# First attention of a two-block transformer kernel: where a group's output is read out of PSUM in the queues of ScalarE and VectorE

## The diff under test

On ScalarE the readout of a group's output moves behind the exponential of the same iteration; on VectorE it moves behind the least and the probabilities of the same iteration. Instructions, their sizes and their semaphores stay as they are.

```diff
@@ ScalarE
             for t in range(MIX_ITEMS + 6):
                 if 0 <= t - 4 < MIX_ITEMS:
                     hi(t - 4)
+                if 0 <= t - 1 < MIX_ITEMS:
+                    exp(t - 1)
                 if t % 8 == 5 and t > 8:
                     output(t // 8 - 1)
-                if 0 <= t - 1 < MIX_ITEMS:
-                    exp(t - 1)
                 g = t // 8 + 1
@@ VectorE
             for t in range(MIX_ITEMS + 6):
                 if 0 <= t - 4 < MIX_ITEMS:
                     lo(t - 4)
-                if t % 8 == 5 and t > 8:
-                    output(t // 8 - 1)
                 if t < MIX_ITEMS:
                     least(t)
                 if 0 <= t - 2 < MIX_ITEMS:
                     probs(t - 2)
+                if t % 8 == 5 and t > 8:
+                    output(t // 8 - 1)
                 g = t // 8 + 1
```

## The computation

```python
def dilated_attention(q, k, v):          # forgetting_attention: a causal softmax with a bias c_i - c_j instead
    ...
        for window, dil in DSWA_CONFIGS:
            idx = t[:, None] - dil * jnp.arange(window // dil + 1)[None, :]
            ...
            s = jnp.einsum("bhqd,bhqnd->bhqn", qs, kg)
            scores.append(jnp.where(idx >= 0, s, NEG_INF))
        ...
            e = jnp.exp(s - m)
            num = num + jnp.einsum("bhqn,bhqnd->bhqd", e, vg)
            den = den + e.sum(axis=-1, keepdims=True)
        return num / den

def first_block(x, mem, ...):
        ...
        yb = dilated_mixer(pb, cos, sin)
        yc = forgetting_mixer(pc, b_forget[l])
        yd = pool_mixer(pd, w_pool[l], pool_scale[l])
        h = h + jnp.concatenate([ya, yb, yc, yd], axis=-1) @ w_out[l]
        h = h + memory_cross_attention(rms_norm(h, g_xa[l]), rms_norm(mem, g_mem[l]), ...)
```

## Where the time went without the edit

| | before |
|---|---|
| median of 3 runs | 1937.41 us (1936.75 to 1939.24) |
| the profiled execution's own time | 1936.9 us |
| its span | 1935.1 us |
| TensorE matmuls (PE) busy | 1889.6 us, 98% |
| VectorE (DVE) busy | 1082.7 us, 56% |
| ScalarE (ACT) busy | 770.7 us, 40% |
| GpSimd (POOL) busy | 261.3 us, 14% |
| chain that ended last | PE 90%, DVE 5%, ACT 2%, issue 1%, POOL 1%, DMA 1% |

### Profiler output for the unedited kernel

One profiled execution on the slowest core, in us unless ns is written; L12 is line 12 of the kernel. 1 busy time (PEld: TensorE's weight loads), 2 busy tenths in 40 slices (PEclk: granted clock), 3 DMA queues, 4 the chain that ended last, 5 costly groups with the idle time before them and its releaser, 6 DMA issues.

```text
span 1935.1 us, 25117 instructions
## 1 busy us (share of the span) xinstructions
PE 1889.6 (98%) x8882; PEld 1551.4 (80%) x8882; DVE 1082.7 (56%) x1558; ACT 770.7 (40%) x1181; POOL 261.3 (14%) x206
## 2 busy tenths in 40 slices
PE   8999999899999999999999999999999999999998
PEld 6877778788788888888888888888787888888886
DVE  5867876577767524656644442254766564444323
ACT  4226654354554413453433332144556443223212
POOL 4702330020000001200100000022544020000001
PEclk9998999999999999998999999999997999999998
DMA  5232222122223332222323233332111132332322
GB/s 177 95 102 67 98 88 88 44 88 98 87 98 98 120 98 92 93 87 66 98 91 101 90 98 97 98 108 92 61 55 34 44 98 98 98 98 96 99 96 78
DMA packets 63861, 174.48 MB, mean 90 GB/s; under 512 B 5428, under 2 KB 26036, under 8 KB 63672
## 3 DMA queue, kind: packets, MB, share of 16 engines
q1 hardware_dynamic: 62448, 169.50, 26.9%
q10 hardware_dynamic: 1016, 2.92, 0.5%
q0 software_dynamic: 336, 1.25, 0.2%
HBM read 171.54 MB, written 2.10 MB: 90 GB/s over the span
## 4 chain that ended last, share of the span: by engine, by line
PE 90%; DVE 5%; ACT 2%; issue 1%; POOL 1%; DMA 1%; SPq 0%; POOLq 0%; DVEq 0%; ACTq 0%
PE ps L444 29%; PE ps L446 28%; PE ps L445 28%; DVE w_lo L1601 1%; PE ps L946 1%; POOL square_sum L2351 1%; DMA w_raw<-in_weights 1%; DVE at_e L2235 1%; PE ps L957 1%; ACT w_hi L1052 1%; DVE at_e L2219 1%; PE ps L648 0%; DVE at_e L1829 0%; PE ps L901 0%; PE ps L639 0%
## 5 line engine op out<-in xcount | busy, mean ns | idle before, releaser
L1601 DVE TENSOR_TENSOR w_lo<-w_raw,w_hi 128x1024 fp32r<-128x1024 f32 x315 | 400.9, 1273 | 478.4 <-ACT w_hi L1052 477.8
L444 PE MATMUL ps<-xg_hi,w_hi 128*128 128x512 f32 (+1 forms) x1448 | 566.7, 391 | 11.2 <-DVE w_lo L1601 9.9
L445 PE MATMUL ps<-xg_lo,w_hi 128*128 128x512 f32 (+1 forms) x1448 | 559.9, 387 | 0.0
L446 PE MATMUL ps<-xg_hi,w_lo 128*128 128x512 f32 (+1 forms) x1448 | 559.4, 386 | 0.0
L1052 ACT ACTIVATE w_hi<-w_raw 128x1024 fp32r<-128x1024 f32 x315 | 331.5, 1052 | 542.7 <-PE ps L446 537.2
L444 PEld LDWEIGHTS ps<-xg_hi,w_hi 128*128 128x128 f32 x1448 | 274.3, 189 | 77.2 <-DVE w_lo L1601 17.0
L446 PEld LDWEIGHTS ps<-xg_hi,w_lo 128*128 128x128 f32 x1448 | 274.3, 189 | 54.9
L445 PEld LDWEIGHTS ps<-xg_lo,w_hi 128*128 128x128 f32 x1448 | 274.5, 190 | 53.7 <-issue 1.0
L444 PE MATMUL ps<-hid_hi,w_hi 128*128 (+1 forms) x528 | 205.6, 389 | 0.0
L445 PE MATMUL ps<-hid_lo,w_hi 128*128 (+1 forms) x528 | 205.5, 389 | 0.0
L446 PE MATMUL ps<-hid_hi,w_lo 128*128 (+1 forms) x528 | 205.5, 389 | 0.0
(11 more groups left out here) (352 smaller groups left out, 2527.0 us busy)
## 6 DMA issues: line engine op xcount, KB each, us to landing
w_raw<-in_weights SPq DMA_DIRECT2D x315, 512.0 KB, 3.4
out_cols<-result SPq DMA_DIRECT2D x8, 256.0 KB, 2.2
x<-in_x_cols SPq DMA_DIRECT2D x2, 512.0 KB, 5.0
x<-in_x_cols SPq DMA_DIRECT2D x1, 1024.0 KB, 8.2
squares<-in_mem_cols ACTq DMA_DIRECT2D x1, 512.0 KB, 3.9
sp_w<-in_spatial ACTq DMA_DIRECT2D x1, 512.0 KB, 4.3
sp_b<-in_spatial_bias ACTq DMA_DIRECT2D x1, 512.0 KB, 5.3
dil<-in_dil_table POOLq DMA_DIRECT2D x1, 448.0 KB, 9.3
```

The costliest lines, as they stand in the source:

```text
L444: nc.tensor.matmul(to, wh, xh, start=start, stop=False)
L445: nc.tensor.matmul(to, wh, xl, start=False, stop=False)
L446: return nc.tensor.matmul(to, wl, xh, start=False, stop=stop)
L1601: nc.vector.tensor_tensor(w_lo[:, u % 2, :], w_raw[:, u % 2, :], w_hi[:, u % 2, :].bitcast(F32), ALU.subtract).then_inc(w_ready, 1)
```

## On the chip

The edit hardly moved the run time (-0.34%).

| | before | after |
|---|---|---|
| median | 1937.59 us (14 runs) | 1930.62 us (14 runs, 1928.89 to 1936.19) |
| ratio | | 0.9966, 95% interval 0.9959 to 0.9974 |
| profiled execution's own time | 1936.9 us | 1930.83 us |
| its span | 1935.1 us | 1929.0 us |
| TensorE matmuls busy | 1889.6 us | 1886.0 us |

The kernel is 7.0 us faster by the medians. The work is the same: VectorE's busy time differs by 0.2 us, and TensorE's, lower by 3.6 us, goes with the higher granted clock. Part of the gain is waiting that went, and part of it is not where the change acts.

A forecast was written before the change was run, and what follows sets the result against it. TensorE was taken to bind the kernel, except at three places where it waits for VectorE's in-order queue. Three groups of 1.23 us, 3.7 us together, off 1937.4 us gave 1933.7 us, range 1931.3 to 1936.8.

The forecast's parts named there:

- Which wait ends last there: Before TensorE's transposes at three places in the first attention: VectorE's in-order queue ends last; waits 1.77, 1.54 and 1.87 us.
- The term per group: First attention, three groups: transposes start up to 1.38 us sooner, readout sticks out by 0.15 us; 1.23 us each, 3.7 us.
- All that follows moves up whole: Work behind the three places hangs on TensorE and comes earlier by the whole 3.7 us, from 1937.4 to 1933.7 us.
- The feared ways to a slower end: Readout delays the next least and the bank's next product: about 2 us more in three groups, 1939.5 us; slower 0.08.
- Moving ScalarE's readout: ScalarE's readout waits for TensorE's product in either order; its exponential merely goes into that wait; no gain counted.

## Looking back

### Why the prediction was right in its direction and wrong in its size

**The main cause.** The place is where TensorE waits to transpose an item's probabilities, three times in the first attention. On VectorE, the readout of a finished group's output (two subtractions, 1.38 us) stood ahead of the least (bias added, least of each row taken) and of the probabilities that TensorE's next transposes waited for. Moved behind them, it fills idle time of VectorE. TensorE's three waits fell from 1.77, 1.54 and 1.87 us to 0.36, none and 0.46 us, and the stretch around the three places, from one weight split of VectorE ahead of the first to one behind the third, took 55.22 us in place of 59.34 us. That is 4.12 of the 7.0 us; the other 2.9 us are told under the step that failed. With VectorE's part of the change alone that stretch took 55.20 us and the kernel 1931.85 us; with ScalarE's part alone the kernel took 1938.70 us, ratio 1.0002. With the change made but TensorE held back until the readout was done it took 1936.58 us. So the shorter wait is the cause of the gain, and the order on VectorE is what shortens it.

**Which wait ends last there: right.** The prediction took VectorE's in-order queue as the bound at these places. The Trainium skill ("PSUM — Partial Sum Buffer", section "Engine vs sequencer instructions") says that the queues of ScalarE, VectorE and GpSimd are strictly first in, first out. The traces agree: at the second place the scores were done at 218.5 us, and the least that reads them started right behind the readout (221.48 us, 1.38 us long), at 222.89 us.

**The term per group: mechanism right, somewhat low.** It was 1.23 us for each of three groups, 3.7 us together. By the splits next ahead of and behind each place the three groups gave 1.33, 1.50 and 1.35 us, and the whole stretch, with 0.07 us lost ahead of the first place, 4.12 us: 0.4 us over the term. The prediction took off 0.15 us per group because the readout is longer than VectorE's idle gap of 1.23 us behind it. At the second place the transposes came 1.60 us sooner (223.98 to 220.56 us, less the 1.82 us of shift that the trace already had there), since VectorE had also stood 0.08 us for ScalarE's half of the readout; the next transposes came 1.51 us sooner (226.77 to 223.44 us). The sticking out cost 0.09 us there and not 0.15, and the start was better than 1.38 us.

**"All that follows moves up whole": the step that failed.** The prediction took it that the work behind the three places would only come earlier, by the waits saved, and would take as long as before; for TensorE's clock it had no term. With 4.12 us the time would have been about 1933.4 us, inside the range of 1931.3 to 1936.8; measured were 1930.62 us, outside of it. What the runs show in its place is a better granted clock, 0.9847 in the mean of 14 executions against 0.9830 in 29 of the kernel before. My estimate from these: 0.0017 of 1937 us is 3.3 us, if TensorE is busy all the time, and 2.9 us are missing. With the old order and the three waits filled with matmuls whose results are thrown away, the stretch took 59.31 us, as before, and the kernel was still 2.3 us faster (1935.12 us, ratio 0.9987, interval 0.9978 to 0.9996). 4.1 and 2.3 us make 6.4 of the 7.0 us, though the 2.3 us may be anything from 0.8 to 4.3 us by that interval. With VectorE's part of the change alone the remainder beside the stretch is 1.5 us.

The mean granted clock of single executions points the same way. It was 0.982 or less in 13 of 29 and 9 of 15 executions of the kernel before, 8 of 10 with ScalarE's part alone and 5 of 10 with the wait kept, which is 35 of 64 with the three stops in. Without long stops it was 0.982 or less in 3 of 14 executions of the changed kernel, 2 of 8 with VectorE's part alone, 0 of 10 and 0 of 11 with the waits filled: 5 of 43. At one and the same clock the changed kernel is still faster, by 2.8 us at 0.982 (medians of 1938.43 us over 12 executions and 1935.59 us over 3), by 5.8 us at 0.984 (1936.79 us over 11, and a single 1930.95 us) and by 5.2 us at 0.985 (1936.54 us over 2 and 1931.38 us over 4). These lie on both sides of the 4.1 us of the order; they are too few to say more than that the rest goes at least in part with the clock.

The Trainium skill ("TensorE: Matmul & The Clock Gate", section "What's actually happening") says that "the default state is throttled, and activity releases the throttle". The traces agree in part: in two kernels that keep the third stop, the granted clock fell to its lower level (1.2 GHz) right behind that stop (0.96 and then 0.87 in two windows of 10 us with ScalarE's part alone), and TensorE, busy all the time, did 66 matmuls in the second window where the kernel before did 78 at full clock. But the clock also fell where TensorE had not stopped as long: between 1515 and 1540 us of the kernel before it is 0.93, with TensorE busy for all 25.00 us and no idle time over 0.76 us in the 35 us ahead of them.

**What stays open.** How the change betters the clock is not shown. Only the low stretch behind the third stop is tied to a stop in a trace. It cost 1.2 to 1.3 us in the two traces where it came, and it is absent from the one trace of the kernel before. The low stretch near 1520 us is a rival to the stops: it stands in all five traces whose work did not come 4.1 us earlier, in those with filled stops too, and in neither of the two whose work did (clock 0.93 against 1.00 over 1515 to 1540 us), and it makes 1.6 us of the 6.0 us between the profiled executions before and after. That it goes with the time at which the work comes is argued from seven traces and not tested. The other large difference between the traces, a clock of 0.86 or 1.00 over 155 to 180 us, lies ahead of the first of the three places, so within one execution the change can't have made it. With 8 to 29 executions a kernel, part of the 2.3 us and of the 2.9 us between 4.1 and 7.0 may be how often each kernel happened to meet such stretches. No run separates that.

**The feared ways to a slower end did not come.** The prediction feared that the readout would now stand in the way of VectorE's next least and of TensorE's next product into the same banks. At the second place the next least started with no idle time behind the readout (222.17 us), the transposes that need it at 223.44 us without a recorded wait, and the next product into these banks at 225.21 us, 3.4 us behind the readout's end, where the prediction had put over 2 us. Moving ScalarE's readout was rightly given no gain: alone it left the waits at 1.77, 1.55 and 1.86 us.

### What to carry to other kernels

In an in-order queue, put the step that another engine waits for ahead of one that only has to be done some iterations later, and put the latter where the engine idles anyway. Here each place gave 1.33 to 1.50 us, about the readout's 1.38 us, which was less than the other engine's wait. Read both at that place and not from the shares of the span. Where the waiting engine is TensorE, leave room in the range for a better clock, and compare the granted clock of several executions before a remainder is put down to the order of the work. A filler that fits into the wait and moves nothing else tests whether the stop itself costs clock; its price is only as sure as the number of executions makes it.

### What the runs showed of the hardware

Three stops of TensorE of 1.5 to 1.9 us, in a stretch where it is otherwise busy, went with a lower clock over many executions: filling them with useless matmuls raised the mean granted clock from 0.983 to 0.985 and took 2.3 us (0.8 to 4.3) off a kernel of 1937 us. In two of the three traces that have the third stop the clock fell behind it. Between 1515 and 1540 us the clock was 0.93 in five traces while TensorE was busy or all but busy throughout, and 1.00 in the two whose work came 4.1 us earlier; the same piece of work took 19.7 to 19.8 us and 18.20 us. An fp32 matmul of 128x512 is two rows in the trace, and three of them in a row took 2.73 us, about 0.91 us each. The same kernel, unchanged, had a mean clock anywhere from 0.981 to 0.985 in its executions, with medians of 1938.43 us at 0.982 and 1936.79 us at 0.984.
